# First SwiGLU products without the shift: the shift's part computed apart and added on the way out of four tiles

## The chip, the cores and the metric

The kernel runs on one core of a Trainium2 chip. The metric is the device time of one execution in microseconds (us). The kernel before takes 1137.66 us (median of 3 runs, 1137.32 to 1138.88).

## What is computed

One layer of a decoder trunk: SwiGLU, a mixer of two attentions, SwiGLU, a last norm. Only the head of the layer is touched, the way into the first SwiGLU:

```python
c_act = jax.nn.silu(c)
mods = c_act @ w_ada[i] + b_ada[i]
sh1, sc1, gt1, sh2, sc2, gt2, sh3, sc3, gt3 = jnp.split(mods, N_MOD, axis=-1)
h = modulate(rms_norm(x, g_ffn1[i]), sh1, sc1)      # h * (1 + scale) + shift
x = x + 0.5 * (1.0 + gt1[:, None, :]) * swiglu(h, w1_ffn1[i], w3_ffn1[i], w2_ffn1[i])
# swiglu(h, w1, w3, w2) = (silu(h @ w1) * (h @ w3)) @ w2
```

x has 512 tokens of 1024 features, w1 and w3 have 2816 columns. So h needs 1024 values sc1 and 1024 values sh1, which are products of the vector c_act with 2048 columns of w_ada.

## The kernel before, in words

**Layout.** Activations lie transposed: a tile k (0 to 7) holds 128 features by 512 tokens. Weights and activations are split into a high and a low part, and each product of a 128x128 weight tile takes three matmuls of 128x512, here called passes: high by high (L379), high by low (L380), low by high (L381). A unit is one 128-column tile of a weight matrix: 8 feature tiles, 24 passes. Units 0 to 3 are the first tiles of w1 and w3 (two of each), units 4, 5 the next tile of w1 and of w3, units 6, 7 the one after, and so on in a loop.

**The head.** SP's queue loads x (`x_tok`), then for g = 0 to 3 a group of w_ada columns (256 of the shift and 256 of the scale, `ada_group`) and the weights of units 0 to 3 for feature tiles 2g and 2g+1 (`weight_group`). TensorE transposes x (L1028), feature tile by feature tile, and ScalarE and VectorE copy the tiles to `xT`. For a group, `row_sums` (L1040) multiplies c_act with the 512 columns in four column strips of the array at once, ScalarE copies the result (`row_copy`, L1333), `columns` (L1050) transposes it, and VectorE adds the strips and the bias (`mods0`, L1525 to L1530). Then VectorE forms root times a_mul times x (`dve_scaled`, L436), ScalarE adds the shift and rounds to the high part (`high_rows`, L1340), and VectorE forms the low part (`dve_low`, L442). `products(g)` runs the passes of units 0 to 3 for the two feature tiles of the group: 24 passes. The row sums and columns of group g+1 stand inside `products(g)`.

**After the head.** `pe_ffn` runs unit 4, one pair of transposes of w_ada sums (`pe_ada`, L510), unit 5, then unit 6 and so on without a pause. The rest of w_ada is worked off meanwhile, 256 columns at a time: loaded into `ada`, multiplied with c_act by 8 instructions of ScalarE (`act_ada_scaled`, L737), added up by GpSimd (L1746 to L1750), transposed by TensorE. ScalarE's `act_pair` takes the Silu of a finished w1 tile (L707), VectorE multiplies by the w3 tile (L763), ScalarE rounds the product (L719), VectorE forms its low part (L766). The weights are split by ScalarE (`w_hi`, L353) and VectorE (`w_lo`, L358). The splits of unit 6 stand in ScalarE's program after both pairs of units 0 to 3 and after the Silu of unit 4's tile.

**Order.** Each engine runs its own list of instructions in the order in which it is written, and semaphores order the engines among each other. Nothing is moved by a scheduler.

## Time and profile before

| | us |
|---|---|
| median of 3 runs | 1137.66 |
| the profiled execution, its own time | 1138.96 |
| its span | 1137.0 |
| first pass of products | 24.63 |
| first pass of unit 4 | 55.96 |
| first pass of unit 6 | 67.89 |

The profile is read by stages of the head and not by its shares: from unit 6 on TensorE is busy nearly without a gap to the end, so what counts in the head is when unit 6 starts. Durations of neighbouring matmuls overlap by their pipelining: the time that one costs is the distance between starts.

### The profile page before, as it was taken

Reading aid. Unit: us, or ns where it says so; the run is one execution under the profiler, and the core shown is the slowest. Engines: PE = TensorE matmul, PEld = TensorE weight load, DVE = VectorE, ACT = ScalarE, POOL = GpSimd, SP = SyncE. Lnnn points to the kernel's source line nnn. Section 1 sums busy time; section 2 is a strip of 40 time slices with the busy share of each in tenths; the row PEclk is TensorE's granted clock in tenths of the full one; section 3 lists DMA queues with packets and bytes.
Section 4 is the critical chain, followed back from the end, with each engine's and each line's share of the span. In section 5 each row is a group of like instructions: output and inputs, shape, how many; then the busy total and the mean of one; then the engine's idle time right before and its main releaser. Section 6 shows DMA issues by size and latency. Waiting matters only on the chain.

```text
span 1137.0 us, 14874 instructions
## 1 busy us (share of the span) xinstructions
PE 1120.1 (99%) x5481; PEld 912.6 (80%) x5481; DVE 564.3 (50%) x912; ACT 506.8 (45%) x878; POOL 181.7 (16%) x114
## 2 busy tenths in 40 slices
PE   7999999999999999999999999999999999999998
PEld 5678888888888888877778788888888888888887
DVE  3544444545344475579985637677333333332232
ACT  5555556465444434235566654454233223322233
POOL 0055354545344501000000000040000000000000
PEclk9999999999999999999999999999999999999999
DMA  9945655565555225223121123322432332333221
GB/s 307 287 148 186 218 186 158 192 225 191 176 175 175 74 75 140 56 52 79 40 73 38 56 75 96 90 75 74 125 97 74 111 110 74 108 119 102 83 70 75
DMA packets 159100, 138.26 MB, mean 122 GB/s; under 512 B 3551, under 2 KB 157522, under 8 KB 159058
## 3 DMA queue, kind: packets, MB, share of 16 engines
q1 hardware_dynamic: 130948, 109.38, 31.1%
q10 hardware_dynamic: 28110, 28.32, 7.7%
q8 instruction: 27, 0.44, 0.2%
q14 instruction: 15, 0.12, 0.0%
HBM read 135.59 MB, written 2.10 MB: 121 GB/s over the span
## 4 chain that ended last, share of the span: by engine, by line
PE 93%; DVE 3%; ACT 2%; DMA 1%; issue 0%; SPq 0%; ACTq 0%
PE ps L379 28%; PE ps L381 27%; PE ps L380 27%; PE ps L1256 2%; PE ps L1234 1%; PE ps L1221 1%; PE ps L1201 1%; DVE w_lo L358 1%; PE ps L1040 1%; DMA x_tok<-in_x 1%; DVE nrm L436 1%; ACT w_hi L353 1%; PE ps L510 1%; ACT ada L737 0%; PE ps L1156 0%; PE ps L1028 0%
## 5 line engine op out<-in xcount | busy, mean ns | idle before, releaser
L358 DVE TENSOR_TENSOR w_lo<-raw,w_hi 128x1024 fp32r<-128x1024 f32 (+1 forms) x164 | 240.9, 1469 | 385.9 <-ACT w_hi L353 385.8
L379 PE MATMUL ps<-h_hi,w_hi 128*128 128x512 f32 x1008 | 399.1, 396 | 2.2 <-DVE h_lo L442 2.0
L381 PE MATMUL ps<-h_hi,w_lo 128*128 128x512 f32 x1008 | 393.5, 390 | 0.0
L380 PE MATMUL ps<-h_lo,w_hi 128*128 128x512 f32 x1008 | 393.4, 390 | 0.0
L353 ACT ACTIVATE w_hi<-raw 128x1024 fp32r<-128x1024 f32 (+1 forms) x164 | 183.6, 1120 | 365.0 <-PE ps L381 364.8
L379 PEld LDWEIGHTS ps<-h_hi,w_hi 128*128 128x128 f32 x1008 | 189.6, 188 | 49.0 <-issue 7.6
L381 PEld LDWEIGHTS ps<-h_hi,w_lo 128*128 128x128 f32 x1008 | 189.6, 188 | 40.4
L380 PEld LDWEIGHTS ps<-h_lo,w_hi 128*128 128x128 f32 x1008 | 189.9, 188 | 37.6 <-issue 0.2
L379 PE MATMUL ps<-g_hi,w_hi 128*128 128x512 f32 x330 | 129.8, 393 | 0.2 <-issue 0.2
L381 PE MATMUL ps<-g_hi,w_lo 128*128 128x512 f32 x330 | 128.6, 390 | 0.0
L380 PE MATMUL ps<-g_lo,w_hi 128*128 128x512 f32 x330 | 128.5, 389 | 0.0
L1746 POOL TENSOR_TENSOR ada<-ada 128x1024 f32<-128x1024 f32 x28 | 67.3, 2402 | 226.0 <-ACT ada L737 226.0
L737 ACT ACTIVATE ada<-ada,c_act 128x256 f32<-128x256 f32 x224 | 92.2, 494 | 0.0
L379 PEld LDWEIGHTS ps<-g_hi,w_hi 128*128 128x128 f32 x330 | 62.0, 188 | 13.0 <-issue 0.6
L381 PEld LDWEIGHTS ps<-g_hi,w_lo 128*128 128x128 f32 x330 | 61.9, 188 | 13.0
L380 PEld LDWEIGHTS ps<-g_lo,w_hi 128*128 128x128 f32 x330 | 62.0, 188 | 12.5
L719 ACT ACTIVATE g_hi<-tmp 128x512 f32 (+1 forms) x44 | 27.8, 632 | 89.1 <-DVE tmp L763 87.1
L1748 POOL TENSOR_TENSOR ada<-ada 128x512 f32<-128x512 f32 x28 | 55.4, 1980 | 2.2
L766 DVE TENSOR_TENSOR g_lo<-tmp,g_hi 128x512 f32 (+1 forms) x44 | 31.5, 715 | 38.9 <-ACT g_hi L719 38.9
L1764 POOL TENSOR_TENSOR part<-raw,mods 128x1024 f32<-128x1024 f32 x4 | 8.4, 2104 | 258.5 <-DMA raw<-in_w_ffn 255.1
L853 DVE SCALAR_TENSOR_TENSOR xT<-ps,o_mul,xT 128x512 f32<-128x512 f32 x23 | 17.3, 750 | 58.5 <-PE ps L381 58.5
L1421 ACT ACTIVATE prob<-prob,nmax 128x128 f32<-128x128 f32 (+2 forms) x64 | 35.1, 551 | 22.4 <-DVE nmax L1664 22.3
(229 smaller groups left out, 1039.8 us busy)
## 6 DMA issues: line engine op xcount, KB each, us to landing
raw<-in_w_ffn SPq DMA_DIRECT2D x42, 1024.0 KB, 5.4
ada<-in_w_ada ACTq DMA_DIRECT2D x27, 1024.0 KB, 5.1
raw<-in_w_ffn SPq DMA_DIRECT2D x16, 1408.0 KB, 6.2
raw<-in_w_in SPq DMA_DIRECT2D x64, 256.0 KB, 3.2
ada<-in_w_ada SPq DMA_DIRECT2D x16, 512.0 KB, 8.9
raw<-in_w_out SPq DMA_DIRECT2D x16, 256.0 KB, 3.1
x_tok<-in_x SPq DMA_DIRECT2D x4, 512.0 KB, 5.4
raw<-in_w_ffn SPq DMA_DIRECT2D x8, 256.0 KB, 7.4
```

The lines of the kernel that those rows point to most:

```text
L353: nc.scalar.activation(tiles_of(w_hi[j % SPL], nk), raw_of(f, j, nk), ACT.Copy).then_inc(hi_done, 1)
L358: nc.vector.tensor_tensor(tiles_of(w_lo[j % SPL], nk), raw_of(f, j, nk), tiles_of(w_hi[j % SPL], nk).bitcast(F32), ALU.subtract).then_inc( ...
L379: nc.tensor.matmul(ps[:, bank, :], hi, rhs_hi, start=start, stop=False)
L380: nc.tensor.matmul(ps[:, bank, :], hi, rhs_lo, start=False, stop=False)
L381: return nc.tensor.matmul(ps[:, bank, :], lo, rhs_hi, start=False, stop=stop)
L719: nc.scalar.activation(g_hi[:, bass.ds(2 * i + jp, 1), :], tmp[:, 2 + jp:3 + jp, :], ACT.Copy).then_inc(ghi_done, 1)
L737: last = nc.scalar.activation(ada[:, b, k, :], ada[:, b, k, :], ACT.Copy, scale=c_act[:, k:k + 1])
L766: nc.vector.tensor_tensor(g_lo[:, bass.ds(2 * i + jp, 1), :], tmp[:, 2 + jp:3 + jp, :], g_hi[:, bass.ds(2 * i + jp, 1), :].bitcast(F32), A ...
L1256: last = nc.tensor.matmul(ps[64 * e:64 * e + 64, B_O, c * P:(c + 1) * P], v[:, s, hp * P + 64 * e:hp * P + 64 * e + 64], probT[:, e, at_ + ...
L1421: last = nc.scalar.activation(p, p, ACT.Exp, bias=nmax[:, m % 2, 3 * e + n, :], scale=-1.0, accum_out=psumq[:, m % 2, 3 * e + n, :])
L1746: nc.gpsimd.tensor_tensor(a[:, 0:4, :], a[:, 0:4, :], a[:, 4:8, :], ALU.add).then_inc(ada_step, 1)
L1748: nc.gpsimd.tensor_tensor(a[:, 0:2, :], a[:, 0:2, :], a[:, 2:4, :], ALU.add).then_inc(ada_step, 1)
```

## The change

Write h = z + s, with z = x * root * a_mul and s the shift. For units 0 to 3 the products use z alone. The shift's part, s times the same weights, is one number per weight column, and is added when the four tiles leave PSUM: as the bias of the Silu for w1, and as an added column in VectorE's multiplication for w3. From unit 4 on h itself is used, as before.

- w_ada is loaded in eight groups of 256 columns: the four of the scale first, each with its weight group, then the four of the shift, then the loads of units 4 to 7 (`first_pair`); the first `ada` tile waits for half of h's low parts, because x's new copy `xr` lies in its place.
- x is transposed by token tiles, each as it lands, into all eight PSUM banks; one of the four sums of squares goes to VectorE.
- VectorE forms `xr` = x * root once; ScalarE forms z's high part with a_mul as its scale (`z_high`), VectorE the low part (`z_low`). Later both are formed a second time with the shift (`h_high`, `h_low`), over z's place.
- Between the passes stand seven row sums of 256 columns (before: three of 512), and six pairs of transposes (before: three fours).
- After unit 4 stand 16 matmuls of 32x256 (`pe_shift_rows`), inside unit 5 four transposes (`pe_shift_columns`).

```diff
@@ act_pair, dve_pair @@
-                nc.scalar.activation(tmp[:, jp, :], ps[:, U0_BANK[0] if first and jp == 0 else 2 * jp, :], ACT.Silu)\
-                    .then_inc(silu_done, 1)
+                if first:
+                    act.wait_ge(corr_done, 1)
+                    nc.scalar.activation(tmp[:, jp, :], ps[:, U0_BANK[2 * jp], :], ACT.Silu, bias=corr[:, jp:jp + 1]).then_inc(silu_done, 1)
...
+                    nc.vector.scalar_tensor_tensor(tmp[:, 2 + jp, :], ps[:, U0_BANK[2 * jp + 1], :], corr[:, 2 + jp:3 + jp],
+                                                   tmp[:, jp, :], ALU.add, ALU.mult).then_inc(g_done, 1)
@@ SP @@
+            ada_group(4)
+            ada_group(5)
+            ada_group(6)
+            first_pair(0)
+            ada_group(7)
+            first_pair(1)
+            sp.wait_ge(hlo_done, KD // 2)
             sp.dma_start(ada[:, 0], ada_cols(0)).then_inc(ada_in[0], 16)
@@ PE @@
+            def between(g, kk, u):
+
+                if g < 2 and (kk, u) == (0, 2):
+                    row_sums(g + 1)
+                if g < 2 and (kk, u) == (1, 0):
+                    pe_columns(pe, g + 1)
+                if g == 2 and u == 1:
+                    row_sums(3 + kk)
+                if g == 2 and u == 3:
+                    pe_columns(pe, 3 + kk)
+                if g == 3 and u == 0:
+                    row_sums(5 + kk)
+                if g == 3 and u == 2:
+                    pe_columns(pe, 5 + kk)
+                if (g, kk, u) == (3, 1, 3):
+                    row_sums(7)
...
+        def pe_shift_rows(pe):
+
+            pe.wait_ge(pad_done, GROUPS)
+            pe.wait_ge(xr_done, KD)
+            for b in range(2):
+                for k in range(KD):
+                    q = k % 4
+                    last = nc.tensor.matmul(ps[32 * q:32 * q + 32, B_SUM, b * 2 * P:(b + 1) * 2 * P], s_pad[:, k, :],
+                                            raw0[k // 2][b][:, k % 2, :], start=k < 4, stop=k >= 4)
+            last.then_inc(corr_psum, 1)
@@ ACT, after the rows of h @@
             hi_u(act, 5)
             act_warm(act, ACT.Silu)
+            act.wait_ge(hlo_done, KD)
+            act_ada(act, 1, 1)
+            act.wait_ge(corr_psum, 1)
+            act.wait_ge(ada0_sum, 2 * GROUPS)
+            nc.scalar.activation(tmp[:, 2, :], ps[:, B_SUM, :], ACT.Copy).then_inc(corr_row, 1)
             act_ada_scaled(act, 16, 0)
             pairs(act, 0, act_pair)
@@ DVE @@
+            def z_low(k):
+
+                dve.wait_ge(xr_done, k + 1)
+                dve.wait_ge(z_hi_done, k + 1)
+                nc.vector.scalar_tensor_tensor(h_lo[:, k, :], xr[:, k, :], a_mul[:, 0, k:k + 1], h_hi[:, k, :].bitcast(F32),
+                                               ALU.mult, ALU.subtract).then_inc(z_lo_done, 1)
+
+            def h_low(k):
+
+                nc.vector.tensor_scalar(nrm[:, k % 4, :], xr[:, k, :], a_mul[:, 0, k:k + 1], mods[:, k:k + 1], ALU.mult, ALU.add)\
+                    .then_inc(u_done, 1)
+                dve.wait_ge(u_done, k + 1)
+                dve.wait_ge(hhi_done, k + 1)
+                nc.vector.tensor_tensor(h_lo[:, k, :], nrm[:, k % 4, :], h_hi[:, k, :].bitcast(F32), ALU.subtract).then_inc(hlo_done, 1)
```

**Place 1: VectorE, from the copies of x to the first products.** Before (w_lo_0_0 and w_lo_0_1 are the low parts of units 0 to 3 for the first group):

```order
L1510 COPY xT<-ps 128x512 [waits xt_psum,cact_done]
L419 RECIPROCAL rtok<-rtok 128x4 [waits sqrt_done]
L421 TENSOR_TENSOR tmp<-ident,rtok 128x512 [waits rstd_done]
L1510 COPY xT<-ps 128x512 [waits xt_psum] x3
L1525 TENSOR_REDUCE mods<-ps 128x2x2 [waits x_even,x_done,ada0_sum]
L1528 TENSOR_TENSOR mods<-mods,cols 128x2x2 [waits mod0_sum]
L1530 SCALAR_TENSOR_TENSOR a_mul<-mods,cols 128x2 [waits mod0_done]
L436 SCALAR_TENSOR_TENSOR nrm<-ps,a_mul,xT 128x512 [waits row_done,mod0_done]
L1518 TENSOR_TENSOR w_lo_0_0_91<-raw_0_0_75,w_hi_0_0_83 128x512 [waits hi0_done]
L1518 TENSOR_TENSOR w_lo_0_1_92<-raw_0_1_76,w_hi_0_1_84 128x512 [waits hi0_done]
L442 SCALAR_TENSOR_TENSOR h_lo<-nrm,mods,h_hi 128x512 [waits hhi_done]
```

Of the change, in the same place:

```order
L1609 COPY xT<-ps 128x512 [waits xt_psum] x2
L433 RECIPROCAL rtok<-rtok 128x4 [waits sqrt_done]
L435 TENSOR_TENSOR tmp<-ident,rtok 128x512 [waits rstd_done]
L1609 COPY xT<-ps 128x512 [waits xt_psum] x2
L1647 TENSOR_TENSOR xr<-ps,xT 128x512 [waits x_even,x_done,row_done]
L1647 TENSOR_TENSOR xr<-ps,xT 128x512
L1623 TENSOR_REDUCE mods<-ps 128x2 [waits ada0_sum]
L1626 TENSOR_TENSOR mods<-mods,cols 128x2 [waits mod0_sum]
L1633 SCALAR_TENSOR_TENSOR a_mul<-mods,cols 128x2 [waits mod0_done]
L1617 TENSOR_TENSOR w_lo_0_0_97<-raw_0_0_81,w_hi_0_0_89 128x512 [waits hi0_done,mod0_done]
L1617 TENSOR_TENSOR w_lo_0_1_98<-raw_0_1_82,w_hi_0_1_90 128x512 [waits hi0_done]
L1653 SCALAR_TENSOR_TENSOR h_lo<-xr,a_mul,h_hi 128x512 [waits z_hi_done,xr_done] x2
```

The multiplication by the root has moved ahead of the columns of the scale, and it is done for two tiles before the first low part.

**Place 2: ScalarE, from the splits of units 4 and 5 to the first Silu.** Before (w_hi_55 and w_hi_56 are the two buffers of high parts, here for units 4 and 5, later for 6 and 7):

```order
L353 ACTIVATE w_hi_55<-raw_0_53 128x1024 [waits raw2_in0]
L731 DMA ada<-in_w_ada 128x8x256 [waits xt_psum]
L353 ACTIVATE w_hi_56<-raw_1_54 128x1024 [waits raw2_in1]
L415 ACT_TABLE_LOAD
L415 ACTIVATE warm<-eps 128x1 [waits const_done]
L737 ACTIVATE ada<-ada,c_act 128x256 [waits ada_in0]
L737 ACTIVATE ada<-ada,c_act 128x256 x7
L707 ACTIVATE tmp<-ps 128x512 [waits g_done,unit_done]
L719 ACTIVATE g_hi<-tmp 128x512 [waits g_done]
```

Of the change, from the last two high parts of h on:

```order
L1430 ACTIVATE h_hi<-xr,mods,a_mul 128x512 [waits z_used,mod0_done]
L1430 ACTIVATE h_hi<-xr,mods,a_mul 128x512 [waits unit_done]
L367 ACTIVATE w_hi_56<-raw_1_54 128x1024 [waits raw2_in1]
L429 ACT_TABLE_LOAD
L429 ACTIVATE warm<-eps 128x1 [waits const_done]
L790 DMA ada<-in_w_ada 128x8x256 [waits hlo_done]
L1451 ACTIVATE tmp<-ps 128x512 [waits ada0_sum,corr_psum]
L796 ACTIVATE ada<-ada,c_act 128x256 [waits ada_in0]
L796 ACTIVATE ada<-ada,c_act 128x256 x7
L765 ACTIVATE tmp<-ps,corr 128x512 [waits corr_done,g_done,unit_done]
L778 ACTIVATE g_hi<-tmp 128x512 [waits g_done]
```

The copy of the shift's row sums (L1451), which waits for TensorE's matmuls behind unit 4, now stands ahead of the eight scalings of `ada` and of the first Silu.

**Place 3: TensorE, between units 4 and 5.** Before, from the last passes of unit 4:

```order
L379 MATMUL ps<-h_hi,w_hi_55 128x512
L380 MATMUL ps<-h_lo,w_hi_55 128x512
L381 MATMUL ps<-h_hi,w_lo_57 128x512
L510 MATMUL ps<-ident,ada 128x128 [waits ada_sum,g_done]
L510 MATMUL ps<-ident,ada 128x128
L379 MATMUL ps<-h_hi,w_hi_56 128x512 [waits lo_done]
```

Of the change, from the last pass of unit 4:

```order
L395 MATMUL ps<-h_hi,w_lo_57 128x512
L624 MATMUL ps<-raw_0_0_81,s_pad 32x256 [waits xr_done,pad_done]
L624 MATMUL ps<-raw_0_0_81,s_pad 32x256
L624 MATMUL ps<-raw_1_0_83,s_pad 32x256 x2
L624 MATMUL ps<-raw_2_0_85,s_pad 32x256 x2
L624 MATMUL ps<-raw_3_0_87,s_pad 32x256 x2
L624 MATMUL ps<-raw_0_1_82,s_pad 32x256 x2
L624 MATMUL ps<-raw_1_1_84,s_pad 32x256 x2
L624 MATMUL ps<-raw_2_1_86,s_pad 32x256 x2
L624 MATMUL ps<-raw_3_1_88,s_pad 32x256 x2
L393 MATMUL ps<-h_hi,w_hi_56 128x512 [waits lo_done]
```

The shift's 16 matmuls stand between the two units, and the transposes of `ada` have moved behind unit 5.

## Rows read from the trace of the kernel before

**Rows 1.** Stretches of the head and one behind: PE, PEld, DVE, ACT, POOL busy (instructions), granted clock, DMA share, GB/s.

```profile
0.00:24.63 24.63, 16.27 (x100) 13.47 (x100) 7.99 (x26) 12.17 (x22) 0.70 (x6) 1.00 0.90 301
24.63:55.95 31.32, 30.29 (x156) 20.07 (x157) 17.49 (x31) 15.89 (x27) 0.00 (x0) 1.00 0.95 303
55.95:67.89 11.94, 11.52 (x52) 8.92 (x50) 5.74 (x5) 7.71 (x18) 8.23 (x5) 1.00 0.27 88
110.00:400.00 290.00, 289.80 (x1298) 237.72 (x1297) 132.66 (x130) 149.44 (x270) 134.84 (x77) 1.00 0.55 177
```

**Rows 2.** Timeline of PE: start, us, line, shapes, count [idle before <-releaser].

```profile
6.31 4.06 PE L410 MATMUL ps<-ones,ident 128*128 128x128 f32 x18
11.49 5.42 PE L1028 MATMUL ps<-ident,x_tok 128*128 128x128 f32 x32 [1.12 <-DMA x_tok<-in_x]
21.07 2.62 PE L410 MATMUL ps<-ones,ident 128*128 128x128 f32 x22
24.63 0.47 PE L379 MATMUL ps<-h_hi,w_hi 128*128 128x512 f32 x1 [0.94 <-DVE h_lo L442]
```

**Rows 3.** Timeline of DVE, from the first copy of x to the first low part.

```profile
13.54 0.69 DVE L1510 COPY xT<-ps 128x512 f32<-128x512 f32 x1 [6.71 <-PE ps L1028]
...
22.54 1.28 DVE L1518 TENSOR_TENSOR w_lo<-raw,w_hi 128x512 fp32r<-128x512 f32 x2
...
23.74 0.74 DVE L442 SCALAR_TENSOR_TENSOR h_lo<-nrm,mods,h_hi 128x512 fp32r<-128x512 f32 x1
```

**Rows 4.** Timeline of PE: a row sum, a four of transposes and the next group.

```profile
25.85 0.39 PE L381 MATMUL ps<-h_hi,w_lo 128*128 128x512 f32 x1
26.16 1.92 PE L1040 MATMUL ps<-ada,c_pad 128*32 128x512 f32 x16
28.02 0.50 PE L379 MATMUL ps<-h_hi,w_hi 128*128 128x512 f32 x1
...
29.30 0.40 PE L381 MATMUL ps<-h_hi,w_lo 128*128 128x512 f32 x1
29.54 0.60 PE L1050 MATMUL ps<-ident,tmp 128*128 128x128 f32 x4
29.90 0.47 PE L379 MATMUL ps<-h_hi,w_hi 128*128 128x512 f32 x1
...
33.23 0.47 PE L379 MATMUL ps<-h_hi,w_hi 128*128 128x512 f32 x1 [0.34 <-DVE h_lo L442]
```

**Rows 5.** Timeline of ACT: the copy of a row sum, and the last group's weights.

```profile
28.16 0.60 ACT L1333 ACTIVATE tmp<-ps 128x512 f32<-128x512 f32 x1 [0.58 <-PE ps L1040]
...
41.95 1.16 ACT L1326 ACTIVATE w_hi<-raw 128x512 fp32r<-128x512 f32 x2 [0.40 <-DMA raw<-in_w_ffn]
```

**Rows 6.** Timeline of ACT, POOL, DVE and PE, from the scalings to unit 6.

```profile
53.47 3.30 ACT L737 ACTIVATE ada<-ada,c_act 128x256 f32<-128x256 f32 x8
56.68 0.57 ACT L707 ACTIVATE tmp<-ps 128x512 f32<-128x512 f32 x1
...
61.04 0.74 POOL L1750 TENSOR_TENSOR ada<-ada 128x256 f32<-128x256 f32 x1
...
65.73 2.10 DVE L358 TENSOR_TENSOR w_lo<-raw,w_hi 128x1024 fp32r<-128x1024 f32 x1 [3.41 <-ACT w_hi L353]
67.89 0.50 PE L379 MATMUL ps<-h_hi,w_hi 128*128 128x512 f32 x1
```

**Rows 7.** Stretches of PE around 443 us: PE busy, granted clock, DMA share, GB/s.

```profile
442.00:443.00 1.00, 1.00 (x3) 0.50 0.33 35
445.00:446.00 1.00, 1.00 (x5) 0.93 0.00 0
```

**Rows 8.** Timeline of PE: matmuls of one column, then two passes in that stretch.

```profile
441.21 0.36 PE L1101 MATMUL ps<-ones,lat_sq 128*128 128x1 f32 x2
...
442.65 0.63 PE L381 MATMUL ps<-h_hi,w_lo 128*128 128x512 f32 x1
443.08 0.63 PE L379 MATMUL ps<-h_hi,w_hi 128*128 128x512 f32 x1
```

More of the change, by code:

```diff
@@ L209, in build_layer @@
         hlo_done = sem("hlo_done")
-        ada0_in = [[sem(f"ada0_in{r}_{half}") for half in range(2)] for r in range(GROUPS)]
+        ada0_in = [[sem(f"ada0_in{r}_{half}") for half in range(2)] for r in range(2 * GROUPS)]
         ada_in = [sem(f"ada_in{b}") for b in range(2)]
@@ L981, in _ @@
             ada_group(2)
[L982 removed]
+            sp.wait_ge(ada0_psum, 1)
             weight_group(2)
@@ L1310, in _ @@
             act_warm(act, ACT.Sqrt)
-            for t in range(QT):
+            for t in (0, 2, 3):
                 act.wait_ge(x_in_done[t], 16)
@@ L1513, in _, with low0 @@
             dve.sem_inc(x_done, KD // 2)
-            def low0(g):
-                for b in range(2):
+            def low0(g, sides=(0, 1)):
+                for b in sides:
                     dve.wait_ge(hi0_done, 2 * g + b + 1)
```

230 lines of the change are left out of this document (150 added, 80 removed).

## Prediction

> **What bounds the kernel now.** I read the stretches first [rows 1]. From 110 to 400 us TensorE is busy 289.8 of 290 us, with 1298 matmuls, so a pass costs 0.23 us: behind the head nothing is waited for, so a later start of the loop is not made up, and an earlier one is not lost. The head is the part with room: 24.63 us before the first pass, 31.32 us in which 96 passes run, 11.94 us from the first pass of unit 4 (I call it T) to that of unit 6. I forecast the start of unit 6, 67.89 us, after which both kernels run the same work in the same order. Its last waits are in the timeline [rows 6]: ScalarE ends eight scalings at 56.77, begins the first Silu at 56.68 (instructions overlap at their ends), comes to unit 6's split last, VectorE's low part ends at 67.83, and the pass starts at 67.89. So unit 6 waits for ScalarE's list, not for TensorE: unit 5 has only just ended. From Silu to unit 6 it is 67.89 - 56.68 = 11.2 us.
>
> **Term 1, the first product.** The transposes start at 11.49, after 1.12 us of waiting for the last token tile, and take 5.42 us for 32 [rows 2]. By token tiles three quarters of them can run from the end of the fillers at 10.37 on. Fillers of 128 columns cost 4.06/18 = 0.226 us each at the start and 2.62/22 = 0.119 later [rows 2]; the transposes of rows 2 average 0.17, so they changed rate within the 32. Where that falls is not known for the change: with 32 at 0.13 to 0.18 from 10.37, they end at E = 14.4 to 16.1; I take 15.2. All copies to `xT` then come at once. VectorE is the longer list (place 1): four copies, a reciprocal, the diagonal, two `xr`, three tiny steps, two low parts of weights, one `z_low`. In the trace such a copy costs 0.69, the two low weights 1.28, a low part 0.74, with starts about 0.05 closer than that [rows 3]. Seven of 0.67 for copies, diagonal and the two `xr`, 0.2, three of 0.2, 1.25 and 0.7 are 7.4 us, begun 0.4 before E: the first pass can start at E + 7.2 = 22.4. That is 2.2 earlier than 24.63 (1.2 to 3.0). The 11 fillers end before, and cost nothing under this list; without it they would hold TensorE until about E + 5.7.
>
> **Term 2, the products.** Before, 24.63 to 55.96. One row sum costs the distance of the passes around it, 28.02 - 25.85 - 0.23 = 1.94, and the next pass is 0.50 long in place of 0.39, so 2.05; four transposes cost 29.90 - 29.30 - 0.23 = 0.37, with the slower next pass 0.45; a change of group about 0.5, 0.34 of it waiting [rows 4]. Three of each are 9.0 us. Added: seven row sums of half the columns and six pairs of transposes. No row shows 256 columns. The bounds are half of 1.94, if the columns set the time, and all of it, if the weight loads do; the 16 records run four at a time (1.86 us from the first start to the next pass, four rounds of 0.46, about two passes of 512 columns each), so the columns set the time, and I take 1.05, near the lower end, with 0.11 for the next pass 1.16. A pair of transposes: 0.32. Together 8.1 + 1.9 + 0.1 for the changes of group, in which the next low parts are ready = 10.1. The stage grows by 1.1, to 32.4 us, and T comes at 22.4 + 32.4 = 54.8, 1.2 us earlier than 55.96. The data are there: before, the last weight group, 12 MiB into the queue, was used at 41.95 [rows 5], and the last shift group lies 13 MiB into it, so at 41.95 x 13/12 = 45.4 at the latest; its row sum comes two passes' groups before T, at about 53. So loading the scale first is paid with four more row sums, and the gain of the early data falls to little.
>
> **Term 3, from T to unit 6: the new wait.** Before, 11.93 us. In the change (places 2 and 3), on TensorE and ScalarE in turn:
> unit 4, 24 passes at 0.228 = 5.5, with a pair of transposes 5.8;
> the shift's 16 matmuls, as many columns as one old row sum, whose copy started 28.16 - 26.16 = 2.0 after its first matmul [rows 4, 5]: 7.8;
> ScalarE's copy of their result, 0.60 [rows 5]: 8.4;
> the eight scalings of `ada`, 3.3 [rows 6]: 11.7;
> then the same list as before from the first Silu to unit 6, 11.2: T + 22.9.
> The scalings were under the products before, and ended 0.8 us after T (53.47 to 56.77). Now they stand behind a wait that ends only with unit 4, and the four tiles' way out, both pairs, the second eight scalings and the split of unit 6 are queued behind them on ScalarE. Beside this, and not last: the transposes of the shift row inside unit 5 and VectorE's sum, about T + 10.7; h's last low part, about T + 5; unit 5's own split, about T + 6.3, against T + 7.9, when TensorE is ready for it; GpSimd's sum of `ada`, which ended 5.0 after the scalings (56.77 to 61.78) [rows 6], at T + 16.7. TensorE ends unit 5 at T + 13.9 and then has nothing but two transposes until T + 22.9: 9 us. Unit 6 starts at 54.8 + 22.9 = 77.7, against 67.89: 9.8 later. Loads are not late there: `ada` is issued when half of h's low parts are done, before T.
>
> **Term 4, the clock after the wait.** In 442 to 443 us the granted clock is 0.50, the 1.2 GHz level, right after TensorE ran matmuls of one column [rows 8]; it is back at 2.4 GHz within 445 to 446 [rows 7]. Passes there start 0.43 us apart [rows 8], in place of 0.23, and some 3.4 us of that cost 1.6. At the start of the program the fillers ran at half rate too [rows 2], though the profile grants 1.00 there. I take 2.0 for the 9 us wait, with 0 if the clock stays up and 3.4 for twice the stretch as the ends. The Trainium skill (TensorE: Matmul & The Clock Gate, What's actually happening) says that "the default state is throttled, and activity releases the throttle"; by that the wait brings the low level back, and the sum is the one with 2.0; without it 9.8 alone would stand. The rows at 442 agree that the level falls, but no row has TensorE idle for so long.
>
> **Sum.** -1.2 + 11.0 (22.9 - 11.93) + 2.0 = +11.8. The profiled execution takes 1138.96, 1.96 more than its span and 1.30 more than the median; so 1150.8 for it, and 1137.66 + 11.8 = 1149.5 for the median, which I predict.
>
> **Rivals.** (a) The clock stays up during the wait: no term 4, 1147.5. For it: two transposes lie in the wait, and GpSimd and ScalarE keep working; against it: rows 7. Chance 0.15. (b) Row sums of 256 columns cost as much as of 512: seven times 0.9 later, 1155.8. For it: 16 weight loads each stay; against it: the four rounds of the wide ones. Chance 0.05. (c) Not slower: the wait is hidden. Its place is ScalarE's first Silu; it decides when that starts by T + 2.7, since then unit 6 is released at T + 13.9, when unit 5 ends anyway, at 68.7: 1138.5, no change that can be measured (a measurement of this kernel tells 0.2%, 2.3 us, from no change). For it: the last passes of units 0 to 3 end at T, so the data are complete but for the shift. Against it: unit 4 alone puts the shift's row at T + 7.8. Chance 0.04. (d) Faster: besides (c), the row sums hide under passes altogether, 8 us less: 1130.5. The trace shows passes waiting for each row sum [rows 4]. Chance 0.02. (e) The change doesn't bring the first product forward at all (E at 17, transposes not done early): 1.8 more, 1151.3, within the range; chance 0.06. The forecast itself has the rest, 0.68.
>
> **Chances and range.** Slower by over 0.2%: 0.94; within 0.2%: 0.04; faster: 0.02. The range goes from (a) with T 2 us earlier and some 1.5 us less wait, 1144.0, to (b): 1155.8.
>
> **What would show it.** In the profile of the change: the first pass near 22.4; row sums of about 1.05; the first pass of unit 4 near 54.8; the copy of the shift's row at T + 7.8; the first Silu at T + 11.7; unit 6 at about 77.7, with two waits of TensorE behind unit 5, 3 us for GpSimd's sum and 5.7 for ScalarE's split; passes 0.43 apart behind it. If the Silu starts before T + 9, term 3 is wrong; if unit 4 starts before 50 us, term 2 is.

## The result and the profile after

The changed kernel takes 1149.41 us (median of 4 runs, 1149.12 to 1149.67), the kernel before beside it 1137.49 (4 runs, 1136.31 to 1138.88): ratio 1.010, 95% interval 1.0087 to 1.0114. It is slower, as forecast (1149.5). The profiled execution takes 1149.12 us with a span of 1147.4; before it was 1138.96 with 1137.0.

The same four stretches as in [rows 1], bounded by the changed kernel's own first passes: of all, of unit 4 (53.54) and of unit 6 (76.38). The columns are those of [rows 1].

```profile
0.00:21.54 21.54, 13.87 (x93) 12.17 (x94) 9.47 (x29) 12.20 (x23) 1.02 (x7) 1.00 0.89 301
21.54:53.54 32.00, 32.00 (x221) 21.52 (x221) 22.04 (x49) 14.22 (x25) 0.00 (x0) 1.00 0.89 282
53.54:76.38 22.84, 14.68 (x89) 10.46 (x87) 10.46 (x17) 15.73 (x29) 8.13 (x5) 0.87 0.33 107
110.00:400.00 290.00, 289.86 (x1297) 237.71 (x1296) 132.18 (x128) 152.99 (x278) 130.72 (x74) 1.00 0.55 175
```

The first pass comes 3.09 us earlier, the products take 0.7 longer, and the third stretch is 22.84 us where it was 11.94, with TensorE busy for 14.68 of them. From 110 to 400 us TensorE is as busy as before (289.86 us against 289.80). TensorE's timeline of the changed kernel (columns as in [rows 2]) shows where:

```profile
10.18 4.66 PE L1096 MATMUL ps<-ident,x_tok 128*128 128x128 f32 x32
...
21.54 0.47 PE L393 MATMUL ps<-h_hi,w_hi 128*128 128x512 f32 x1 [1.14 <-DVE h_lo L1653]
...
22.77 0.40 PE L395 MATMUL ps<-h_hi,w_lo 128*128 128x512 f32 x1
23.10 1.07 PE L1108 MATMUL ps<-ada,c_pad 128*32 128x256 f32 x16
24.10 0.50 PE L393 MATMUL ps<-h_hi,w_hi 128*128 128x512 f32 x1
...
59.47 1.93 PE L624 MATMUL ps<-raw,s_pad 128*32 128x256 f32 x32
...
70.38 0.66 PE L524 MATMUL ps<-ident,ada 128*128 128x128 f32 x2 [2.81 <-POOL ada L1889]
...
76.38 0.79 PE L393 MATMUL ps<-h_hi,w_hi 128*128 128x512 f32 x1 [5.34 <-DVE w_lo L372]
```

A narrow row sum costs 24.10 - 22.77 - 0.23 = 1.10. TensorE waits 2.81 and 5.34 us behind unit 5; unit 6 starts 8.49 later than in [rows 6]. What it waits for is read from ScalarE's, GpSimd's and VectorE's timelines:

```profile
61.47 0.60 ACT L1451 ACTIVATE tmp<-ps 128x512 f32<-128x512 f32 x1 [1.75 <-PE ps L624]
61.96 3.30 ACT L796 ACTIVATE ada<-ada,c_act 128x256 f32<-128x256 f32 x8
65.16 0.68 ACT L765 ACTIVATE tmp<-ps,corr 128x512 f32<-128x512 f32 x1
...
69.51 0.72 POOL L1889 TENSOR_TENSOR ada<-ada 128x256 f32<-128x256 f32 x1
...
73.20 1.99 ACT L367 ACTIVATE w_hi<-raw 128x1024 fp32r<-128x1024 f32 x2
...
74.28 4.26 DVE L372 TENSOR_TENSOR w_lo<-raw,w_hi 128x1024 fp32r<-128x1024 f32 x2 [3.50 <-ACT w_hi L367]
```

ScalarE waits until 61.47 for the shift's matmuls, then works without a long pause down its list: copy, scalings, Silus, more scalings, and only at 73.20 the split of unit 6. In [rows 6] the same scalings ended at 56.77.

The clock: stretches of one microsecond, columns as in [rows 1], so the granted clock is the third figure from the end.

```profile
70.00:71.00 1.00, 0.62 (x2) 0.29 (x2) 0.78 (x1) 1.00 (x4) 0.23 (x1) 0.63 0.00 0
71.00:72.00 1.00, 0.04 (x1) 0.00 (x0) 0.00 (x0) 1.00 (x4) 0.00 (x0) 0.50 0.00 0
...
79.00:80.00 1.00, 1.00 (x4) 0.71 (x4) 0.14 (x1) 0.73 (x2) 0.13 (x1) 0.50 1.08 382
...
81.00:82.00 1.00, 1.00 (x6) 0.82 (x5) 0.08 (x1) 1.00 (x4) 0.00 (x0) 1.00 1.10 347
```

It fell to 1.2 GHz between 70 and 71 us, where TensorE ran nothing but two transposes between its two stops, and was back at 2.4 about 4 us after unit 6 had begun. From unit 6 to unit 7 it took 7.63 us instead of 5.71: 1.92 lost. So 8.49 + 1.92 = 10.41, and the spans differ by 10.4.

### The profile page after: what moved, and what is told of

The parts are those of the page before. It is cut to its first block, busy times and chain, and to the rows that moved or that the text cites. A ratio compares the mean times of both kernels' runs of the same rounds, so it can differ in the third digit from the quotient of the medians.

```text
span 1147.4 us, 15141 instructions
## 1 busy us (share of the span) xinstructions
PE 1124.5 (98%) x5577; PEld 915.6 (80%) x5577; DVE 575.8 (50%) x943; ACT 512.4 (45%) x889; POOL 182.0 (16%) x115
## 4 chain that ended last, share of the span: by engine, by line
PE 94%; DVE 2%; ACT 2%; issue 0%; ACTq 0%; DVEq 0%
PE ps L393 28%; PE ps L395 28%; PE ps L394 28%; PE ps L1333 2%; PE ps L1311 1%; PE ps L1298 1%; PE ps L1278 1%; DVE w_lo L372 1%; PE ps L1108 1%; PE ps L524 1%; ACT ada L796 1%; PE ps L1233 0%; PE ps L718 0%; PE ps L716 0%; PE ps L717 0%; ACT prob L1517 0%
## 5 line engine op out<-in xcount | busy, mean ns | idle before, releaser
L394 PEld LDWEIGHTS ps<-g_lo,w_hi 128*128 128x128 f32 x330 | 62.0, 188 | 12.5
```

Source lines behind the costliest of these rows:

```text
L394: nc.tensor.matmul(ps[:, bank, :], hi, rhs_lo, start=False, stop=False)
```

## The experiments

Theory: the order of ScalarE's list sets unit 6, and the clock adds its part. Rival 1: the shift's own data do (their matmuls, row and columns). Rival 2: the clock has no part. Since the first pass moves by up to two microseconds from one execution to the next, positions are counted from it. The table is read from TensorE's timelines; a unit's position is that of its first pass. A ratio is that of the times to those of the kernel before, run beside.

| kernel | first pass | unit 4 | unit 6 | unit 7 | unit 8 | unit 16 | median, us | ratio to before, interval |
|---|---|---|---|---|---|---|---|---|
| before | 24.63 | +31.33 | +43.26 | +48.97 | +54.54 | +99.07 | | |
| before_again | 23.73 | +31.33 | +43.67 | +49.41 | +54.98 | +99.59 | | |
| changed | 21.54 | +32.00 | +54.84 | +62.47 | +68.04 | +112.57 | 1149.41 | 1.0087 to 1.0114 |
| e1_split_early | 20.14 | +32.01 | +49.01 | +57.03 | +64.21 | +108.77 | 1144.47 | 1.0034 to 1.0061 |
| e2_ada_inside | 19.72 | +31.97 | +47.55 | +57.02 | +64.18 | +108.75 | 1142.87 | 1.0029 to 1.0062 |
| e5_fillers | 21.09 | +32.05 | +54.91 | +60.62 | +66.19 | +110.73 | 1145.65 | 1.0043 to 1.0077 |
| e4_no_correction | 20.96 | +32.04 | +52.48 | +61.08 | +66.65 | +111.19 | 1146.91 | 1.0053 to 1.0087 |
| e3_order_mended | 20.73 | +32.03 | +45.76 | +51.46 | +57.15 | +102.61 | 1139.68 | 1.0003 to 1.0020 |
| e6_mended_vector | 20.85 | +31.97 | +45.68 | +51.39 | +57.07 | +102.58 | 1138.85 | 0.9996 to 1.0014 |
| e8_feature_tiles | 20.99 | +32.00 | +54.84 | +61.89 | +67.46 | +112.02 | 1148.64 | 1.0082 to 1.0112 |
| e7_before_token | 23.37 | +31.37 | +45.45 | +51.17 | +56.72 | +101.26 | 1138.45 | 0.9993 to 1.0010 |
| e9_token_mended | 23.60 | +31.39 | +42.52 | +47.98 | +57.01 | +103.29 | 1139.05 | 0.9988 to 1.0012 |
| e10_columns_early | 24.16 | +32.35 | +43.48 | +48.92 | +57.07 | +101.75 | 1139.08 | 0.9992 to 1.0014 |
| e11_before_order | 24.29 | +31.32 | +42.46 | +47.92 | +53.63 | +98.17 | 1136.32 | 0.9976 to 0.9994 |

The kernel before, run beside them, had medians of 1138.45 (e1, e2, e4, e5), 1138.43 (e3, e6, e7, e8), 1138.77 (e9, e10) and 1138.31 (e11).

### e1_split_early: the split of unit 6 ahead

```diff
             act_ada(act, 1, 1)
+            hi_u(act, 6)
             act.wait_ge(corr_psum, 1)
...
             lo_u(dve, 5)
+            lo_u(dve, 6)
             dve.wait_ge(corr_cols, 1)
```

> The changed kernel with one thing moved: the high and low part of unit 6's weights are formed right behind those of unit 5, ahead of the copy of the shift's row sums, the eight scalings and the first Silu, instead of behind the Silu of unit 4's tile; the first round of the loop over pairs is written out for that. Theory (the order of ScalarE's list sets unit 6): ScalarE idles from 59.7 to 61.5 us and the raw weights are there, so the split fits before the copy and moves nothing behind it. Then the last thing that unit 6 waits for is no longer its low part but what stands ahead of it on TensorE, the transposes of ada behind GpSimd's sum, which end at about 70.7; unit 6 starts at 70.6 to 71.1 instead of 76.4, and the time falls by 5.4 to 1144.0 us, or to 1142.1 if the clock also stays up, which is unlikely with TensorE stopped from 67.6 to 70.4. Rival 1 (the shift's own data sets unit 6: its row, columns and Silus): unit 6 stays at 76.4 and the time at 1149.4.

The timelines of ScalarE and TensorE in this kernel:

```profile
58.25 1.06 ACT L367 ACTIVATE w_hi<-raw 128x1024 fp32r<-128x1024 f32 x1
...
68.99 0.41 PE L524 MATMUL ps<-ident,ada 128*128 128x128 f32 x2 [2.81 <-POOL ada L1895]
69.15 0.48 PE L393 MATMUL ps<-h_hi,w_hi 128*128 128x512 f32 x1
...
76.98 0.44 PE L524 MATMUL ps<-ident,ada 128*128 128x128 f32 x2 [2.10 <-POOL ada L1895]
...
78.22 0.63 PE L393 MATMUL ps<-h_hi,w_hi 128*128 128x512 f32 x1
```

One of its stretches of a microsecond behind the second stop (columns as in [rows 1], the granted clock third from the end):

```profile
78.00:79.00 1.00, 1.00 (x3) 0.79 (x3) 0.00 (x0) 1.00 (x4) 0.00 (x0) 0.50 1.10 390
```

Unit 6 starts 5.83 us earlier, and only the place of this split in two lists was changed: the shift's data do not set unit 6, and rival 1 falls. But the gain does not last. Behind unit 6 TensorE waits again, 2.10 us for GpSimd's second sum, since the second scalings are as late as before; and this time the clock falls there (0.50 from 78 to 81 us; passes 0.43 apart), not at unit 6. At unit 16 the gain is 3.80. The time, 1144.47, lies at the forecast's 1144.0, though not by the forecast's way: it had the clock fall at the first stop and no second one.

### e2_ada_inside: and ada's transposes inside unit 6

```diff
-                    if j == 1:
-                        pe.wait_ge(g_done, 3)
-                        pe_ada(pe, 0, 0)
...
+                        if j == 2 and kk == 3:
+                            pe_ada(pe, 0, 0)
```

> The kernel with the early split of unit 6, and besides the two transposes of the first ada tile moved from between units 5 and 6 to behind the fourth feature tile of unit 6, so that TensorE doesn't wait for GpSimd's sum ahead of unit 6. Theory: unit 6 now waits only for the bank that VectorE's second product empties, at 69.0 in the changed kernel; it starts at 69.0 to 69.2 and the stop is 1.5 us instead of 2.8 and 5.3. If a stop that short leaves the granted clock up, the time is 1149.4 - 7.3 - 1.9 = 1140.2 us; if it falls all the same, 1142.1. Rival 1: 1149.4. Rival 2 (the clock has no part in the loss): 1142.1 and passes 0.23 us apart in both this and the changed kernel.

TensorE's timeline:

```profile
67.27 0.47 PE L393 MATMUL ps<-h_hi,w_hi 128*128 128x512 f32 x1 [1.53 <-DVE tmp L823]
...
76.53 0.56 PE L524 MATMUL ps<-ident,ada 128*128 128x128 f32 x2 [3.30 <-POOL ada L1894]
```

Unit 6 waits for VectorE's second product, as forecast, 1.46 us less than in e1. The stop at the next transposes grows from 2.10 to 3.30, and unit 7 starts at +57.02 against +57.03: the same. So a stop taken away at unit 6 was worth nothing once unit 7 was set by the next late item of the same list. I had looked at one stop only; both forecasts (1140.2 and 1142.1) leave the second out, and 1142.87 is not evidence for the upper one.

### e5_fillers: work in the stops

```diff
                     if j == 1:
+                        pe.wait_ge(corr_done, 1)
+                        pe_keep_busy(11)
                         pe.wait_ge(g_done, 3)
                         pe_ada(pe, 0, 0)
+                        pe_keep_busy(22)
```

> The changed kernel with work added: 11 idle products of 128x128 on TensorE between unit 5 and the transposes of ada, and 22 between these and unit 6, into a bank that nothing reads by then; 11 of them took 2.69 us at 17.7 us. They fill the two stops of 2.8 and 5.3 us, so that TensorE works right up to unit 6. Theory (of the 10.4 us lost, 1.9 are the clock, which fell because TensorE stood): the granted clock stays at 1.00 through 67 to 81 us, unit 6 starts at 76.4 as before or up to 0.5 later, its first passes are 0.23 us apart instead of 0.43, and the time falls by 1.4 to 1.9 us to 1147.5 to 1148.0, by adding work. Rival 2 (the clock is not worth anything): the time stays at 1149.4 or rises by the fillers' overhang.

TensorE's timeline (each filler is two records):

```profile
67.04 2.62 PE L424 MATMUL ps<-ones,ident 128*128 128x128 f32 x22
...
70.23 5.08 PE L424 MATMUL ps<-ones,ident 128*128 128x128 f32 x44
76.00 0.50 PE L393 MATMUL ps<-h_hi,w_hi 128*128 128x512 f32 x1 [0.69 <-DVE w_lo L372]
76.33 0.39 PE L394 MATMUL ps<-h_lo,w_hi 128*128 128x512 f32 x1
```

Unit 6 is where it was (+54.91 against +54.84), its passes are 0.23 apart from the second on, and unit 7 comes 1.85 earlier: with more work, the clock's part is given back. Rival 2 falls. The time, 1145.65, is below the 1147.5 to 1148.0 expected, and the spans differ by 3.9. Of the remaining 2.0, 0.45 is the earlier first pass; the other 1.6 lie behind unit 16 (1011.7 us from there to the end, 1013.3 in the changed kernel), where the changed kernel's clock fell once more, at 452 to 456 us, and here did not, by one of e5's stretches of a microsecond there (columns as in [rows 1], the granted clock third from the end):

```profile
450.00:451.00 1.00, 1.00 (x6) 0.79 (x6) 0.97 (x6) 1.00 (x3) 0.00 (x0) 1.00 0.29 30
```

In the kernel before it was 0.50 at that place of the program [rows 7].

### e4_no_correction: the shift's part left out

```diff
-                    act.wait_ge(corr_done, 1)
...
-                    if j == 0:
-                        pe_shift_rows(pe)
...
-            act.wait_ge(corr_psum, 1)
             act.wait_ge(ada0_sum, 2 * GROUPS)
-            nc.scalar.activation(tmp[:, 2, :], ps[:, B_SUM, :], ACT.Copy).then_inc(corr_row, 1)
```

> Left out of the changed kernel: the shift's part for units 0 to 3, that is the 16 matmuls behind unit 4, the copy and the four transposes of their row, the sum of its strips, and the adding at the Silu and at VectorE's product; so units 0 to 3 are formed as if the shift were zero there. The scalings of ada, the Silus and the split of unit 6 stay in their order on ScalarE. Theory: the scalings no longer wait behind the copy but start when ScalarE is free and ada has landed, at 59.7 to 60.5, the first Silu at 63.0 to 63.8 instead of 65.16, and unit 6, which is queued behind them, at 74.2 to 75.0 instead of 76.4; the stretch saves 1.4 to 2.2 us of the 10.4 that were lost, although all of the added data path is gone, and TensorE, with 2.6 us less to do, stops longer. Time 1147.0 to 1148.0. Rival 1 (the shift's own data sets unit 6): with the data path gone, unit 6 starts behind unit 5, at 65 to 67 us, and the time is below 1140.

ScalarE's and TensorE's timelines:

```profile
70.25 1.99 ACT L367 ACTIVATE w_hi<-raw 128x1024 fp32r<-128x1024 f32 x2
...
73.44 0.79 PE L393 MATMUL ps<-h_hi,w_hi 128*128 128x512 f32 x1 [5.53 <-DVE w_lo L372]
```

With the whole data path gone, unit 6 is only 2.36 us earlier, and still waits 5.53 for the same split; the time is 1146.91 where 1147.0 to 1148.0 was expected. What stays late is the list: here the scalings stand behind unit 5's split and the load of the Silu's table instead of behind the copy. Rival 1, which asked for unit 6 right behind unit 5 and a time below 1140, falls a second time: the wait for the shift's row is worth these 2.36 us at unit 6, and 1.39 at unit 7, since behind unit 6 the clock stays low for longer here (8.60 us from unit 6 to unit 7).

### e3_order_mended: all the arithmetic, lists in the order of need

```diff
+                        if j == 0 and kk == 4:
+                            pe_shift_rows(pe)
+                        if j == 1 and kk == 0:
+                            pe_shift_columns(pe)
+                        if j == 2 and kk == 3:
+                            pe_ada(pe, 0, 0)
+                        if j == 3 and kk == 6:
+                            pe_ada(pe, 1, 1)
...
-            act_ada_scaled(act, 16, 0)
+            act_ada_scaled(act, 16, 0, lambda: hi_u(act, 6))
```

> The changed kernel with the whole of its arithmetic, and the lists put in the order of need from unit 4 to unit 9. TensorE: the shift's 16 matmuls stand inside unit 4 behind its fifth feature tile, the four transposes behind the first tile of unit 5, the transposes of ada behind the fourth tile of unit 6 and the seventh of unit 7. ScalarE: the split of unit 6 stands amid the first eight scalings, both Silus of units 0 to 3 ahead of the roundings of their products, the split of unit 7 amid the next scalings, that of unit 8 ahead of the third. VectorE follows. Theory (only the order of the lists made the stops): unit 5 runs into unit 6 without a stop, unit 6 starts 45.8 to 46.3 us behind the first pass (54.84 in the changed kernel, 47.55 with unit 6's split early and ada's transposes inside it, of which 1.53 were a wait; 43.26 in the kernel before), no stop of 2 to 3 us follows at unit 8, and the clock stays up. From 1142.0 us, the profiled run of the kernel with the transposes inside unit 6, this takes 1.5 + 3.3 + 1.8: 1135.4 where the clock stays up at 445 us too, up to 2 more where it falls there. Rival (the stop moves on once more, to units 8 or 9, since ScalarE is late by as much as the copy of the shift's row waits): a stop of 1.5 to 3 us between 73 and 90 us, 1138 to 1140.

TensorE's timeline at the change from unit 5 to unit 6, and the only stop left up to unit 16:

```profile
66.26 0.39 PE L395 MATMUL ps<-h_hi,w_lo 128*128 128x512 f32 x1
66.49 0.39 PE L393 MATMUL ps<-h_hi,w_hi 128*128 128x512 f32 x1
...
83.97 0.44 PE L524 MATMUL ps<-ident,ada 128*128 128x128 f32 x2 [0.48 <-POOL ada L1912]
```

Unit 5 runs into unit 6, nine microseconds of stretch are gone, the clock stays up through the head: the order alone made the stops. The time, 1139.68, is above the 1135.4 to 1137.4 expected. I had added up what e2 lost in stops, but e2's profiled run had the earliest first pass of all (19.72, here 20.73), and in this one the clock fell for longer at 440 to 447 us (1015.4 us from unit 16 to the end, 1011.6 in e2). The comparison that holds is with the kernel before: at unit 16 this kernel is at +102.61 where that is at +99.07. TensorE does 3.54 us more (0.70 in the products, 1.66 in unit 4 with the shift's matmuls, the rest in transposes, the 0.48 wait and small pieces), about as much as the first pass is earlier; against the second profile of the kernel before it is 3.02. With mended lists the change still ends 0.12% above the kernel before, and the interval (1.0003 to 1.0020) leaves 1 out: a small loss, and no gain.

### e6_mended_vector: VectorE's second root later

```diff
             root_scaled(0)
-            root_scaled(1)
...
                 z_low(2 * g)
+                if g == 0:
+                    root_scaled(1)
                 z_low(2 * g + 1)
```

> The kernel with the lists put in the order of need from unit 4 to unit 9, and one more move on VectorE: the second multiplication of x by its root stands behind the first low part of the products' input instead of ahead of the columns of the scale. Theory: VectorE forms the first low part 0.65 us earlier (two multiplications took 1.28 us at 17.65 us in the changed kernel), the first pass comes 0.5 to 0.65 us earlier against the end of the transposes, and the time is 0.5 us under that of the mended kernel: 1134.9, up to 2 more where the clock falls at 445 us. Rival (ScalarE's high parts or the weights set the first pass): no difference between the two.

In TensorE's timeline of this kernel the first pass waits 0.55 us for VectorE where it waited 1.14 in e3:

```profile
20.85 0.47 PE L393 MATMUL ps<-h_hi,w_hi 128*128 128x512 f32 x1 [0.55 <-DVE h_lo L1675]
```

So 0.59 was gained there, and 0.83 in the median against e3, with intervals that overlap; the 1134.9 expected started from e3's 1135.4, and is missed with it. The position on the axis (20.85 against 20.73) does not show it, since the transposes began 0.45 later in this execution.

### e8_feature_tiles and e7_before_token: what brings the first pass forward

e8: the changed kernel with the transposes by feature tiles.

```diff
             for t in range(QT):
                 pe.wait_ge(x_in_done[t], 16)
-                for k in range(KD):
+            for k in range(KD):
+                for t in range(QT):
                     last = nc.tensor.transpose(ps[:, k, t * P:(t + 1) * P], x_tok[:, t, k * P:(k + 1) * P], ident[:, :])
```

> The changed kernel with the transposes of x by feature tiles again, all four token tiles waited for first, into all eight banks; nothing else is undone. Theory: the last quarter of x lands at about 11 us, so the transposes run from 11.2 to 15.5 instead of 10 to 14.5, and since the copies of the first tiles run beside them the copies end as much as 0.5 us later only; first pass 0.3 to 1.3 us later than with token tiles (19.7 to 21.5 in five profiles), time 1149.7 to 1150.7. Rival (the order of transposes brings the whole 3.1 us): first pass at 24 to 24.6, time 1152 to 1152.5.

TensorE's timeline of e8, the transposes and the first pass:

```profile
11.29 3.69 PE L1097 MATMUL ps<-ident,x_tok 128*128 128x128 f32 x32 [1.25 <-DMA x_tok<-in_x]
...
20.99 0.47 PE L393 MATMUL ps<-h_hi,w_hi 128*128 128x512 f32 x1 [1.14 <-DVE h_lo L1653]
```

They answer the question: the transposes start 1.1 us later than in the changed kernel and end at 14.98 (there 14.84); in the kernels with token tiles they took 3.66 to 4.66 us, so their end would be expected up to a microsecond earlier, but the copies run beside the transposes here, and the first pass at 20.99 is only 0.3 behind the mean of the six with token tiles (20.70). So by this one execution the order by token tiles brings 0.3 of the 3 us, at the low end of the theory and less than the 1.8 by which those six differ; the rival, with its first pass at 24 or later, falls. The time, 1148.64, is even 0.8 below the changed kernel's, within the scatter, where 1149.7 to 1150.7 was expected. The eight banks remain: in the kernel before, which has four, TensorE waited for a copy between the transposes (before_again, below).

e7: the kernel before with token tiles, eight banks and a square on VectorE.

```diff
-            for k in range(KD):
-                bank = (0, 1, 2, 3)[k % 4]
-                if k >= 4:
-                    pe.wait_ge((x_even, x_done)[k % 2], k // 2 - 1)
-                for t in range(QT):
+                for k in range(KD):
...
-            for t in range(QT):
+            for t in (0, 2, 3):
                 act.wait_ge(x_in_done[t], 16)
```

> The kernel before with one part of the change alone: x is transposed by token tiles as they land, into all eight PSUM banks, and one of the four sums of squares goes to VectorE. The shift stays in the rows of h. Theory (the first pass is brought forward by the earlier transposes and by the half-sized first loads together): the transposes end at 13 to 15 us instead of 16.9, but the row sums of 512 columns need 2 MB of w_ada where the changed kernel needs 1, at 350 to 400 GB/s some 2.7 us later, so they can't run before about 16.5; the first pass comes at 23.3 to 24.0 instead of 24.63, and the time falls by 0.6 to 1.3 against the kernel before. Rival (the order of transposes brings the whole 3.1 us forward by itself): first pass at 21.5 to 22, 2.6 to 3 us less.

TensorE's timeline of e7, with one row of ScalarE's (51.95):

```profile
9.89 4.10 PE L1026 MATMUL ps<-ident,x_tok 128*128 128x128 f32 x32
15.53 1.12 PE L1071 MATMUL ps<-tmp,ones 128*128 128x512 f32 x2 [1.54 <-DVE tmp L422]
16.58 2.02 PE L1039 MATMUL ps<-ada,c_pad 128*32 128x512 f32 x16
...
51.95 1.06 ACT L354 ACTIVATE w_hi<-raw 128x1024 fp32r<-128x1024 f32 x1 [2.09 <-DMA raw<-in_w_ffn]
...
62.83 0.41 PE L511 MATMUL ps<-ident,ada 128*128 128x128 f32 x2 [2.49 <-POOL ada L1756]
```

The transposes end at 13.99, yet the row sum starts at 16.58 (15.01 in the changed kernel), and the first pass comes at 23.37, as expected, but not only for the reason given: the row sum stands behind the matmul of the root (15.53), which waits 1.54 us for VectorE's diagonal, while the load, my reason, holds it up little (in e9, with the same head, its second half waited 0.40 us for w_ada). The changed kernel has the row sum ahead of that matmul. Four kernels with this head have their first pass at 23.37 to 24.29, 23.86 in the mean, against 24.18 without it, which is within the scatter. And the 1.26 us that were gained here against the first profile of the kernel before were lost again behind unit 4: weights landed later than ScalarE wanted them (2.09 us at 51.95), its list slipped, and TensorE waited 2.49 for GpSimd's sum. The time is that of the kernel before (1138.45 against 1138.43), where 0.6 to 1.3 less was expected.

### e9, e10, e11: can the kernel before be mended in the same way?

e9: e7 with ada's transposes inside units 5 and 7 and the split of unit 6 ahead of the second scalings.

```diff
+                        if j == 1 and kk == 5:
+                            pe.wait_ge(g_done, 3)
+                            pe_ada(pe, 0, 0)
+                        if j == 3 and kk == 3:
+                            pe_ada(pe, 1, 1)
...
+            if first and jp:
+                hi_u(act, 6)
```

> The kernel before with x transposed by token tiles into eight banks, as in the run that did this alone, and with its lists behind the head put in the order of need: the transposes of ada inside unit 5 (behind its sixth tile) and unit 7 (behind its fourth) instead of behind units 4 and 6, and the split of unit 6 ahead of the second scalings. Theory (the 1.26 us by which the first pass came earlier there were given back at the wait of 2.49 us for GpSimd's sum behind unit 4): unit 8 starts 54.3 to 54.6 us behind the first pass, as in the kernel before (54.54), instead of 56.72, and the time falls by 1.9 to 2.2 against that run, to 1136.3 to 1136.6, so 0.8 to 1.3 below the kernel before. Rival (the loads set the head: weights landed at 26.6 and 52.0 us while ScalarE waited for them, so a mended order meets the next wait for a load): unit 8 at 55.5 or later, no gain over the kernel before.

ScalarE's and TensorE's timelines of e9:

```profile
73.64 1.31 ACT L744 ACTIVATE ada<-ada,c_act 128x256 f32<-128x256 f32 x3 [3.59 <-DMA ada<-in_w_ada]
...
77.33 1.99 ACT L354 ACTIVATE w_hi<-raw 128x1024 fp32r<-128x1024 f32 x2
...
80.61 0.49 PE L380 MATMUL ps<-h_hi,w_hi 128*128 128x512 f32 x1 [3.15 <-DVE w_lo L359]
```

The rival was right: units 6 and 7 come earlier (+42.52, +47.98), then ScalarE waits 3.59 us for a load with the split of unit 8 queued behind it, and TensorE stops 3.15. The time is 1139.05, where 1136.3 to 1136.6 was expected.

e10: in e9, the transposes of a row three passes earlier and the row's copy ahead of the split.

```diff
-                        if g < GROUPS - 1 and kk == 1 and u == 0:
+                        if g < GROUPS - 1 and kk == 0 and u == 3:
                             columns(g + 1)
...
-                    high0(g + 1)
                     row_copy(g + 1)
+                    high0(g + 1)
```

> The kernel of e9_token_mended with two more moves: the transposes of the row of group g+1 stand three passes earlier inside the products of group g, and ScalarE copies the row ahead of splitting that group's weights, for which it waited 1.90 us at 26.6 us in the run with token tiles alone. Theory: three waits of 0.33 us for the low part of h ahead of groups 1 to 3 go, unit 4 starts 30.4 to 30.7 us behind the first pass instead of 31.37, and the time is 0.7 to 1.0 below that of the kernel without these moves. Rival (weights, not the row, come last): 31.3, no gain.

VectorE's and TensorE's timelines of e10:

```profile
28.84 1.29 DVE L1535 TENSOR_TENSOR w_lo<-raw,w_hi 128x512 fp32r<-128x512 f32 x2 [2.62 <-ACT w_hi L1340]
...
33.10 0.47 PE L380 MATMUL ps<-h_hi,w_hi 128*128 128x512 f32 x1 [0.65 <-DVE h_lo L443]
```

A miss, in the other direction: the waits grew from 0.34 to 0.65 and the products from 31.39 to 32.35. VectorE's list has the group's low weights ahead of the columns, and those now wait 2.62 us for the split that I had put behind the copy.

e11: e9 with ScalarE's list mended one round further (the third load of ada issued earlier, the split of unit 8 ahead of the scalings that wait for it).

```diff
+            if second and jp == 0:
+                act_ada(act, 2, 0)
...
+            if second and jp == 0:
+                hi_u(act, 8)
             if f == 0 and not (first and jp == 0):
                 act_ada_scaled(act, 16 * i + 16, jp)
```

> The kernel of e9_token_mended, with ScalarE's list mended one round further, as in the kernel e3_order_mended: the load of the third ada tile is issued ahead of the Silu of unit 4's tile, the split of unit 8 stands ahead of the third scalings, which waited 3.59 us for that load at 73.6 us, and that of unit 9 behind the next Silu. The shift stays in the rows of h. Theory (the gain of the first pass goes as often as a stop takes its place, and stays once none does): unit 8 starts 54.3 to 54.6 us behind the first pass instead of 57.01, unit 16 98.9 to 99.3 instead of 103.29, and the time is 0.8 to 1.3 below the kernel before. Rival (a further stop behind unit 9, or a load that sets the pace): no gain.

TensorE's waits of 0.9 us and over in the whole program, but for the one for the first loads (line, what it waited for: us in total, times, longest):

```profile
PE ps L380 <- DVE h_lo L443: 2.0, 4, 0.9
PE ps L1097 <- DVE tmp L422: 1.5, 1, 1.5
PE ps L1184 <- ACT relu L1402: 0.9, 1, 0.9
```

None of them lies between units 4 and 16 (the first two are in the head, the third much further on). Unit 16 is at +98.17 (0.9 less than in the kernel before), and the time is 1136.32: 0.15% below the kernel before, beyond the uncertainty (0.9976 to 0.9994), and the best of all kernels here. Both are better than expected (+98.9 to +99.3, and 0.8 to 1.3 us below; the medians differ by 2.0). The later fall of the clock (last section) does not make this gain: the five runs of e11 with a mean granted clock of 0.999 took 1135.46 to 1136.20, the seven such runs of the kernel before 1136.71 to 1138.06. It has the shift in the rows of h, as before.

before_again: a second profile of the kernel before.

> The kernel before once more, for a second profile of it. Theory (the first pass comes at another time in each execution, by as much as in the changed kernel, 19.7 to 21.5 us): first pass at 23.0 to 25.5, unit 4 31.3 us behind it, unit 8 54.5 behind it. Rival (the head of the kernel before is steady): first pass within 0.2 of 24.63.

TensorE's timeline of this execution, the second half of the transposes and the first pass:

```profile
14.05 1.97 PE L1028 MATMUL ps<-ident,x_tok 128*128 128x128 f32 x16 [1.03 <-ACT xT L1319]
...
23.73 0.47 PE L379 MATMUL ps<-h_hi,w_hi 128*128 128x512 f32 x1 [0.94 <-DVE h_lo L442]
```

The first pass moves by 0.9 us between two executions of the same program. The wait of 1.03 for a copy of x, between two halves of the transposes, is that of the four banks.

## Why the prediction was right, and where it was off

**Term 1 (first pass): mis-sized by 0.9.** Forecast 22.4, measured 21.54, just outside the 1.2 to 3.0 that I gave the gain (3.09). The transposes ended at 14.84 where I took 15.2, and VectorE's list behind them took 6.70 where I took 7.2. The reason that I gave, token tiles, is not the main one: e8 loses 0.3 without them. What e8 keeps is eight banks, an end of the transposes 1.0 to 1.9 us earlier than in the two profiles of the kernel before (14.98 against 16.91 and 16.02), and 6.01 us from there to the first pass, against 7.7. But eight banks are not enough either: e7 has them, with token tiles, and its first pass comes 0.3 earlier in the mean. There, as in the kernel before, VectorE stands before the columns of the row sum; its timeline in the kernel before, then in e7:

```profile
21.27 0.17 DVE L1525 TENSOR_REDUCE mods<-ps 128x4 f32<-128x16 f32 x1 [3.63 <-PE ps L1050]
```

```profile
20.01 0.17 DVE L1531 TENSOR_REDUCE mods<-ps 128x4 f32<-128x16 f32 x1 [3.34 <-PE ps L1049]
```

In the changed kernel and in e8 it has no such wait. This speaks for the earlier transposes counting only where the row sum, too, is out of the way; no run changes that alone. How these 1.7 us divide between the narrower row sum, its place ahead of the root's matmul and the multiplication by the root ahead of the columns was not taken apart. Part of the size is scatter: six profiles with the changed kernel's head lie between 19.72 and 21.54 (mean 20.70), two of the kernel before at 24.63 and 23.73 (mean 24.18), so 3.5 on average.

**Term 2 (products): right, 0.4 too high.** 32.00 against 32.4. (289.8 us over 1298 matmuls are 0.22 and not 0.23; the sums go by the distance of starts, which is 0.23.) A row sum costs 1.10 (I took 1.05, near the lower bound, and rival (b) with the full price is out); a pair of transposes is about 0.22 instead of 0.32, by the distance of the passes around one (25.36 to 25.73) and the next pass 0.08 longer. That the gain of the smaller first load is paid with four more row sums stands.

**Term 3 (from unit 4 to unit 6): right in every step.** From T, the first pass of unit 4 (53.54): the copy of the shift's row at +7.9 (7.8 forecast), the first Silu at +11.6 (11.7), unit 6 at +22.84 (22.9), the two stops 2.81 and 5.34 (3 and 5.7). e1, e4 and e3 show that it is the list and not the data, which was argued only. Rival (c) asked for a Silu by T + 2.7; it came at T + 11.6.

**Term 4 (the clock): 1.9 against 2.0.** e5 gives it back by filling the stops, 1.85. Rival (a) is out. The sentence of the Trainium skill (TensorE: Matmul & The Clock Gate, What's actually happening) that stood in the prediction, by which activity releases the throttle, agrees with these rows: 0.50 from 71 us, with TensorE standing until 76.38, to 80 us, with TensorE at work.

**Sum.** On the profiled executions I forecast +11.8, and +10.2 was measured, 1.3 from terms 1 and 2, with the rest in small pieces. That the median agrees to 0.1 is partly luck: the profiled run of the kernel before lay 1.3 above its median then, and its medians in the later studies, 1138.3 to 1138.8, lie 0.6 to 1.1 above the 1137.66 that I started from. What probably stands against the 1.3 us of terms 1 and 2 is the later fall of the clock, for which the prediction has no term: all four runs of the changed kernel show a mean granted clock of 0.993, and its profile has that fall (452 to 456 us); three of the four runs of the kernel before (1136.31 to 1137.66) lie where its runs without the fall lie in the later studies. The clock of these three is not on record, so this is not shown.

**What the prediction did not ask** is what comes behind unit 6. It was enough here, since unit 6 was late enough to cover it: GpSimd's second sum of ada ended at 79.1, and unit 7 began at 84.01. The moment that unit 6 was freed (e1, e2) that sum became the bound.

## What to carry to other kernels

A wait put into an engine's list delays everything written behind it, needed by it or not: list what stands behind, and move ahead what depends on none of it. When a stop is removed, look at the next two or three items that the same late engine feeds; until they move too, the gain ends at the first of them (e1 and e2 differ by 1.46 us at unit 6 and by 0.01 at unit 7). And price an earlier start against the work that it adds to the engine that bounds the rest: here 3.0 to 3.5 us against 3.5.
